# Recurrent branch of a two-block layer on one core: 11 tiles of 126 features in place of 16 of 84, with decays and scans in PSUM

### What does this kernel compute?

```python
def rg_lru(x, w_a, b_a, w_x, b_x, lam):
    xb = x.reshape(bsz, s, RNN_BLOCKS, RNN_BLOCK_W)                    # 16 x 84
    r = jax.nn.sigmoid(jnp.einsum('bsnc,ncd->bsnd', xb, w_a).reshape(bsz, s, D_RNN) + b_a)
    i = jax.nn.sigmoid(jnp.einsum('bsnc,ncd->bsnd', xb, w_x).reshape(bsz, s, D_RNN) + b_x)
    log_a = LRU_C * r * jax.nn.log_sigmoid(lam)
    a = jnp.exp(log_a)
    u = jnp.sqrt(-jnp.expm1(2.0 * log_a)) * (i * x)
...
    return h

def second_block(x, ...):
    h = rms_norm_2(x, norm1_g)
    (rx, rgate, q, kc, vc, ks, vs, kw, vw, nsa_g, mg_rnn, mg_attn) = jnp.split(h @ w_in, splits, axis=-1)
    hr = rg_lru(causal_dwconv(rx, rnn_conv_w, rnn_conv_b), rg_w_a, rg_b_a, rg_w_x, rg_b_x, lru_lambda)
    y_rnn = (hr * jax.nn.gelu(rgate)) @ w_rnn_out
    o = nsa(q, kc, vc, ks, vs, kw, vw, nsa_g, ...)
    x = x + (sigmoid(mg_rnn) * y_rnn + sigmoid(mg_attn) * (o @ w_attn_out)) @ w_out
...
```

### Which lines change?

The 1344 features are packed as 11 tiles of 126 (the last of 84), so that two tiles hold three blocks; the stream drops from 52 to 39 quarters in this branch. The gates become 252x252 block-diagonal matrices over two tiles, six quarters with zeros. Decays go to PSUM banks 3 to 7 (the last tile to SBUF), and the scan writes in place there; the order of tiles, square roots and products follows the banks that the `z2` blocks want, and these wait for them. Of the output projection's parts three have three slots and one has two.

```diff
-RB, RW = 16, 84
-R_BLOCKS = 2 * RB // QUARTERS
+RN = RB * RW
+TW = 3 * RW // 2
+RT_N = -(-RN // TW)
+RG_N = -(-RB // 3)
...
+        PAIR_ORDER = (4, 0, 1, 2, 3)
+        TILE_ORDER = (8, 9, 10, 0, 1, 2, 3, 4, 5, 6, 7)
+        ROOT_ORDER = (slice(8, RT_N), slice(0, 4), slice(4, 8))
+        def decay_bank(p):
+            return 3 if p == 4 else 4 + p
+        def decay_at(n):
+            return PS[0:TW, decay_bank(n // 2), (n % 2) * S:(n % 2 + 1) * S] if n < RT_N - 1 else RX[0:TW, :]
+        def z_bank(i, t):
+            return ((2, 0), (1, 3))[i][t] if i < 2 else 4 + (2 * i + t) % 4
...
-            for i in range(2 * RB):
...
+            for i in range(RT_N):
+                if i >= 8:
+                    pe.wait_ge(sem("conv_done"), i - 3)
+                free_slot("rx", i, feature_major("rx", i, TW, PS[0:TW, x_bank(i), 0:S], norm="n3" if i == 0 else None))
+            for n in range(RT_N):
...
+                for k in range(2):
+                    for i, tile in enumerate(tiles):
+                        last = pe.matmul(PS[0:TW, 4 + n % 4, k * S:(k + 1) * S], w[:, k, o, i, 0:TW], XC[0:TW, tile, :],
+                                         start=(i == 0), stop=(tile == tiles[-1]))
...
+            for i in range(RT_N):
+                if i >= 3:
+                    pe.wait_ge(sem("r_kept"), i - 2)
+                free_slot("ry", i, feature_major("ry", i, TW, PS[0:TW, y_bank(i), 0:S]))
             def z2(i):
-                if i == 0:
-                    pe.wait_ge(sem("rgate_kept"), 2 * RB)
-                elif i >= 2:
+                if i < 2:
+                    pe.wait_ge(sem("r_kept"), RT_N - 1 + i)
+                if 1 <= i < 4:
+                    pe.wait_ge(sem("rec_out"), 2 * i - 1)
+                if i >= 4:
                     pe.wait_ge(sem("z2_kept"), 2 * (i - 1))
-                token_major(f"z{i}", hT, lambda t, o: 4 + (2 * i + t) % 4)
+                token_major(f"z{i}", hT, lambda t, o: z_bank(i, t))
...
+            RO_PARTS = (range(0, 3), range(3, 6), range(6, 9), range(9, RT_N))
             def ro(i):
-                pe.wait_ge(sem("fours_split"), i + 1)
-                token_major(f"ro{i}", hT, lambda t, o: 4 + 2 * t + o, per=1, rows=P, first=(i == 0), last=(i == 3),
-                            inner=D, c0=4 * (i % 2))
+                for n in RO_PARTS[i]:
+                    pe.wait_ge(sem("fours_split"), n // 4 + 1)
...
...
             def decay(n):
-                act.activation(RX[0:RW, n, :], RT[0:RW, n, :], ACT.Exp,
-                               scale=sp[0:RW, 6, n:n + 1]).then_inc(sem("decay_exp"), 1)
+                act.activation(decay_at(n), RT[0:TW, n, :], ACT.Exp,
+                               scale=sp[0:TW, 6, n:n + 1]).then_inc(sem("decay_exp"), 1)
...
-            for j in range(4):
-                link(dve.scalar_tensor_tensor(four(IT, j), four(RX, j), 1.0, four(IT, j), ALU.add, ALU.mult))
-                dve.wait_ge(sem("root_tanh"), j + 1)
-                link(dve.tensor_tensor(four(IT, j), four(IT, j), four(XC, j), ALU.mult))
-                for n in range(4 * j, 4 * j + 4):
-                    ins = dve.tensor_tensor_scan(XC[0:RW, n, :], RX[0:RW, n, :], IT[0:RW, n, :], 0.0, ALU.mult, ALU.add)
+            def lengths(ts):
...
+                a_ = PS[0:TW, decay_bank(ns[0] // 2), :] if len(ns) == 2 else RX[0:TW, :]
+                link(dve.scalar_tensor_tensor(it, a_, 1.0, it, ALU.add, ALU.mult))
+                dve.wait_ge(sem("root_tanh"), [r.start <= ns[0] < r.stop for r in ROOT_ORDER].index(True) + 1)
+                link(dve.tensor_tensor(it, it, xc, ALU.mult))
+                for n in ns:
+                    ins = dve.tensor_tensor_scan(decay_at(n), decay_at(n), IT[0:TW, n, :], 0.0, ALU.mult, ALU.add)
+                link(ins)
+            def recurrent_out(ts):
...
+                dve.tensor_tensor(tiles(XC, ts), h, tiles(RGT, ts), ALU.mult).then_inc(sem("rec_out"), 1)
+            pairs = [slice(2 * p, 2 * p + 2) for p in PAIR_ORDER]
+            for p in (0, 1, 2):
+                lengths(pairs[p])
+            recurrent_out(pairs[0])
+            for p in (3, 4):
+                lengths(pairs[p])
+            for p in (1, 2, 3, 4):
+                recurrent_out(pairs[p])
+            lengths(slice(RT_N - 1, RT_N))
+            recurrent_out(slice(RT_N - 1, RT_N))
```

More of the change, by code:

```diff
@@ L93, in plan @@
     order += [f"u{m}" for m in range(U_BLOCKS)] + [f"v{m}" for m in range(U_BLOCKS)]
-    order += [f"r{i}" for i in range(R_BLOCKS // 2)] + ["rgate"] + [f"r{i}" for i in range(R_BLOCKS // 2, R_BLOCKS)]
+    order += ["rx", "rg", "ry"]
     order += [f"z{i}" for i in range(Z2B)]
-    order += ["cmp"] + [f"ro{i}" for i in range(4)] + ["ao0", "ao1", "oo0", "oo1"]
+    order += ["cmp", "ro", "ao0", "ao1", "oo0", "oo1"]
     for f in range(F_B):
@@ L102 @@
 ORDER = plan()
-AT = {n: i for i, n in enumerate(ORDER)}
-N_QUARTERS = QUARTERS * len(ORDER)
+LENGTH = {n: {"rx": RT_N, "rg": RG_N, "ry": RT_N, "ro": RT_N}.get(n, QUARTERS) for n in ORDER}
+START = dict(zip(ORDER, np.cumsum([0] + [LENGTH[n] for n in ORDER]).tolist()))
+N_QUARTERS = sum(LENGTH.values())
 def quarter_no(name, q):
     if name in PAIRED:
-        return QUARTERS * AT[name] + 2 * q
+        return START[name] + 2 * q
     if name in PAIRED.values():
[L113 to L119, removed]
+        return START[name] - QUARTERS + 2 * q + 1
+    return START[name] + q
+NAME_AT = {quarter_no(n, q): n for n in ORDER for q in range(LENGTH[n])}
+SPLIT = [NAME_AT[b].rstrip("0123456789") in ("in", "pq", "u", "v", "rx", "ry", "z", "ro", "ao", "oo", "fg", "fv",
                                                 "dn") for b in range(N_QUARTERS)]
@@ L252, in build_program @@
         XN2 = take(T, D)
[L253 to L257, removed]
+        RX = take(S)
+        RGT = take(RT_N, S)
+        XC = take(RT_N, S)
+        at_rt = T * Z2W + 704 + T * 48 + T * D + S + 2 * RT_N * S
+        RT = take(RT_N, S)
+        IT = take(RT_N, S)
         GATE_ROWS = slice(96, 96 + GATES // 2)
@@ L421, in _ @@
             small = sem("small_loaded")
-            quarters = a["stream"].rearrange("b q p n -> (b q) p n")
+            quarters = a["stream"]
             def quarter_ap(b):
@@ L770, in _ @@
             transposes("n3", XN2, "norm_scaled", nth_norm("n3", T, T))
[L772 to L788, removed]
@@ L802, in z2 @@
-            def z2(i):
-                if i == 0:
-                    pe.wait_ge(sem("rgate_kept"), 2 * RB)
-                elif i >= 2:
+            for i in range(RT_N):
+                if i >= 8:
+                    pe.wait_ge(sem("conv_done"), i - 3)
+                free_slot("rx", i, feature_major("rx", i, TW, PS[0:TW, x_bank(i), 0:S], norm="n3" if i == 0 else None))
+            for n in range(RT_N):
+                q, o = n // 2, n % 2
+                tiles = [2 * q + i for i in range(2) if 2 * q + i < RT_N]
+                wait_loaded(pe, "rg", q)
+                w = ring[0:TW, quarter_no("rg", q) % RING, :].rearrange("p (k o i n) -> p k o i n", k=2, o=2, i=2)
+                pe.wait_ge(sem("conv_done"), tiles[-1] + 1)
+                if n >= 4:
+                    pe.wait_ge(sem("rgate_kept"), 2 * (n - 3))
+                for k in range(2):
+                    for i, tile in enumerate(tiles):
+                        last = pe.matmul(PS[0:TW, 4 + n % 4, k * S:(k + 1) * S], w[:, k, o, i, 0:TW], XC[0:TW, tile, :],
+                                         start=(i == 0), stop=(tile == tiles[-1]))
+                if n == tiles[-1]:
+                    free_slot("rg", q, last)
+                else:
+                    last.then_inc(sem("rgate_done"), 1)
@@ L840, in _ @@
                 free_slot("cmp", q, last)
+            RO_PARTS = (range(0, 3), range(3, 6), range(6, 9), range(9, RT_N))
             def ro(i):
-                pe.wait_ge(sem("fours_split"), i + 1)
-                token_major(f"ro{i}", hT, lambda t, o: 4 + 2 * t + o, per=1, rows=P, first=(i == 0), last=(i == 3),
-                            inner=D, c0=4 * (i % 2))
+                for n in RO_PARTS[i]:
+                    pe.wait_ge(sem("fours_split"), n // 4 + 1)
+                    wait_quarter("ro", n)
+                    w = slot("ro", n, D)
+                    for t in range(T):
+                        for o in range(T):
+                            ins = product(pe, PS[:, 4 + 2 * t + o, :], hT[:, n % 8, t * P:(t + 1) * P],
+                                          w[:, 0, o * NB:(o + 1) * NB], start=(n == 0), stop=(n == RT_N - 1))
+                    free_slot("ro", n, ins)
             pe.wait_ge(sem("z2_kept"), 2 * Z2B)
@@ L1166, in _ @@
             split_high("n3", lambda c: col("n1", c))
-            for i in range(RB):
-                ahead(f"r{i // QUARTERS}", i % QUARTERS)
+            for i in range(RT_N):
+                ahead("rx", i)
             act.wait_ge(sem("decay_ready"), 1)
-            for n in range(RB):
-                if n % 4 == 3:
```

(169 more changed lines are left out.)

92 lines of the change are left out of this document (36 added, 56 removed).

### What does the profiler show before the change?

How to read it: one execution, slowest core, us unless ns; L and a number is a source line. 1 busy time by engine, 2 the same in 40 slices (tenths; PEclk the granted TensorE clock), 3 DMA queues, 4 the chain that set the end, 5 groups by cost and what they waited for, 6 DMA issues and landing times.

```text
span 1736.8 us, 27719 instructions
## 1 busy us (share of the span) xinstructions
PE 1597.0 (92%) x9959; PEld 1398.7 (81%) x9959; DVE 1170.0 (67%) x1695; ACT 867.8 (50%) x1475; POOL 1153.6 (66%) x468
## 2 busy tenths in 40 slices
PE   1788977999999999999999999899978988899999
PEld 1665536999999999978888888889757756789987
DVE  6564546899937777768888888652995276268760
ACT  1443204555566666645555555559634455354452
POOL 0662005689986666668888888759974821668886
PEclk9899889999999999999999999999989899999999
DMA  7645255455454444445555555546544610445554
GB/s 266 222 150 193 100 218 188 157 181 176 161 184 143 137 143 137 146 141 192 192 194 191 192 193 194 164 159 195 179 136 130 198 61 13 145 146 184 182 183 143
DMA packets 79271, 286.94 MB, mean 165 GB/s; under 512 B 8785, under 2 KB 9297, under 8 KB 79058
## 3 DMA queue, kind: packets, MB, share of 16 engines
q1 hardware_dynamic: 78464, 283.51, 49.1%
q10 hardware_dynamic: 722, 2.27, 0.4%
HBM read 284.70 MB, written 1.05 MB: 165 GB/s over the span
## 4 chain that ended last, share of the span: by engine, by line
PE 77%; DVE 11%; POOL 4%; ACT 3%; issue 3%; DMA 2%; ACTq 0%; SPq 0%; POOLq 0%; DVEq 0%
PE PS L340 22%; PE PS L341 21%; PE PS L342 21%; POOL low L1921 4%; PE PS L338 3%; DVE region L1743 2%; DMA ring<-in_stream 2%; PE PS L719 2%; PE PS L461 1%; PE PS L718 1%; DVE region L1460 1%; PE PS L783 1%; PE PS L551 1%; ACT region L979 1%; DVE region L1747 1%
## 5 line engine op out<-in xcount | busy, mean ns | idle before, releaser
L1921 POOL TENSOR_TENSOR low<-ring,high 128x1024 fp32r<-128x1024 f32 x464 | 1153.4, 2498 | 572.5 <-ACT high L914 572.2
L914 ACT ACTIVATE high<-ring 128x1024 fp32r<-128x1024 f32 x464 | 488.2, 1058 | 438.3 <-PE PS L342 412.8
L340 PE MATMUL PS<-hTh,high 128*128 128x256 f32 (+1 forms) x1728 | 494.1, 286 | 6.1 <-POOL low L1921 4.6
L341 PE MATMUL PS<-hTl,high 128*128 128x256 f32 (+1 forms) x1728 | 489.6, 283 | 0.0
L342 PE MATMUL PS<-hTh,low 128*128 128x256 f32 (+1 forms) x1728 | 489.0, 283 | 0.0
L340 PE MATMUL PS<-high,hTh 128*128 128x512 f32 x960 | 381.7, 398 | 18.2 <-POOL low L1921 14.1
L341 PE MATMUL PS<-low,hTh 128*128 128x512 f32 x960 | 377.8, 394 | 0.0
L342 PE MATMUL PS<-high,hTl 128*128 128x512 f32 x960 | 377.3, 393 | 0.0
L340 PEld LDWEIGHTS PS<-hTh,high 128*128 128x128 f32 (+1 forms) x1728 | 322.9, 187 | 7.9 <-POOL low L1921 3.9
L1691 DVE TENSOR_TENSOR hTl<-region,hTh 128x256 fp32r<-128x256 f32 x128 | 289.2, 2260 | 58.7 <-ACT hTh L1146 58.7
L341 PEld LDWEIGHTS PS<-hTl,high 128*128 128x128 f32 (+1 forms) x1728 | 323.0, 187 | 0.1
(11 more groups left out here) (282 smaller groups left out, 1634.2 us busy)
## 6 DMA issues: line engine op xcount, KB each, us to landing
ring<-in_stream SPq DMA_DIRECT2D x536, 512.0 KB, 3.3
X<-in_x SPq DMA_DIRECT2D x1, 1024.0 KB, 4.9
region<-in_band ACTq DMA_DIRECT2D x1, 1024.0 KB
result<-X SPq DMA_DIRECT2D x4, 256.0 KB, 2.0
region<-in_skeys ACTq DMA_DIRECT2D x1, 512.0 KB
region<-in_consts ACTq DMA_DIRECT2D x1, 352.0 KB, 3.6
region<-in_wpool ACTq DMA_DIRECT2D x1, 256.0 KB
cols<-in_cols SPq DMA_DIRECT2D x1, 228.0 KB, 5.0
```

Source lines behind the costliest of these rows:

```text
L340: pe.matmul(out_, sh, mh, start=start, stop=False, **kw)
L341: pe.matmul(out_, sh, ml, start=False, stop=False, **kw)
L914: act.activation(high[:, b % RING, :], ring[:, b % RING, :], ACT.Copy).then_inc(rounded[b % RING], 1)
L1921: pool.tensor_tensor(low[:, b % RING, :], ring[:, b % RING, :], high[:, b % RING, :].bitcast(F32), ALU.subtract).then_inc(left[b % RING], 1)
```

### How long did it take before?

| | us |
|---|---|
| median of 3 runs | 1739.95 |
| lowest, highest | 1735.2, 1740.91 |
| profiled execution | 1738.6 |
| its span | 1736.8 |
| PE busy in the span | 1597.0 (92%) |
| DVE busy | 1170.0 (67%) |
| ACT busy | 867.8 (50%) |
| POOL busy | 1153.6 (66%) |
| chain that ended last: PE, DVE | 77%, 11% |

### Did it help?

The kernel now needs 2.4% less time.

| | before | after |
|---|---|---|
| median of 3 runs, us | 1739.95 | 1695.35 |
| lowest, highest | 1735.2, 1740.91 | 1695.2, 1699.72 |
| span of the profiled execution | 1736.8 | 1693.4 |
| weight quarters moved in the profile | 536 | 523 |

The changed kernel takes 0.9761 of the time before, 95% interval 0.9728 to 0.9794: 44.6 us less. The two spans differ by 43.4 us. Cut at the same events, they give it back stretch by stretch; the times are starts in the two traces. The first stretch starts with the span, and 0.7 us of its 13.3 came ahead of the branch: VectorE's first product with the gate, ahead of the second block's norm, starts at 1095.40 us before and at 1094.67 after.

What follows compares the result with a forecast made beforehand. The prediction took TensorE as the limit around the change, except for one 10.6 us wait for VectorE. Savings of 13.9, 12.5, 10.6 and 9.5 less 4.3 made 42.2; with about 2 kept back, 1700 us, range 1690 to 1717.

Steps and rivals of the forecast that it cites:

- The two halves: Branch projection on TensorE: 11 quarters in place of 16 in each half, saving 13.9 us in the first, 12.5 in the second.
- The gates: Gate products on TensorE: 42 full fp32 products in place of 32, 18.1 us in place of 13.8, costing 4.3.
- TensorE's wait for the queries: TensorE's wait for the first query transpose, as VectorE finishes the recurrence late: the whole 10.6 us was to go.
- The recurrence: VectorE's chain, decays and results in PSUM: most scans about 0.7 us, some 30 us from near 1188 to near 1220.
- scans of 2.8 us: Case on VectorE: if the recurrence's scans stayed at 2.8 us, the kernel was estimated at 1724 us.
- The output projection: Output projection on TensorE, 11 slots in place of 16: three parts lose one slot each, 8.2 us together; 9.5 in all.
- The last part: Output projection's last part, hidden behind the softmax of the compressed keys except for 1.25 us: about 1.3 us gained.
- the sum of 42.2: Total saving in us: 13.9 and 12.5 (projection), less 4.3 (gates), plus 10.6 (wait) and 9.5 (output projection).
- The 2 us kept back: Allowance of about 2 us, held back from the predicted saving for new hand-overs at the gates.

### Why was the prediction right, and where it missed?

The prediction was 1700 us in a range of 1690 to 1717; the kernel took 1695.35. The mechanisms held in the main; some terms missed, and they missed in both directions.

The main cause of the gain is the shorter projection of the branch, 22 quarters in place of 32, on a TensorE that is full there: in the kernel before it was busy for 44.8 of 44.8 us in the first half and for 45.7 of 45.8 in the second. Putting ten quarters back alone took the kernel from a ratio of 0.976 to 0.978 (two runs) to 0.9922, 24 to 28 us of the 44.6.

The two halves were to save 13.9 and 12.5 us. From the first product of each to the first behind it they saved 12.8 and 12.4. The first fell short in part by the clock: it started at the lower level (1.2 GHz) in both kernels, for 2.0 us after and for 0.7 before. The second came out by luck. The prediction's pace of 2.7 us a quarter gives 13.5 us for five quarters, and not 12.5; the pace was 2.86 us (45.8 for 16), which would have given 14.3. Some 2 us of that did not come: TensorE waited 1.4 us for GpSimd's remainders in the shorter half, and not at all in that half before.

The gates were to cost 4.3 us more on TensorE, for 42 products in place of 32; they cost 4.7.

TensorE's wait for the queries was to go whole, as their norm would wait only for the squares of block 4. (The blocks are the nine of queries, keys, values and merge gates, counted from 0.) The wait went from 10.6 to 3.0 us: after those squares, VectorE still needs 11.2 us (1247.8 to 1259.0) for sums and products, which the prediction left out, and TensorE's block 5 ends 3 us sooner. That step missed by 3.0 us. The stretch still gave 11.2 us, because the blocks also came faster: from the first copy to the fifth, 44.1 us against 46.5, and block 5 took some 1.3 us less. The slower GpSimd is not why: with decays back in SBUF, GpSimd's quarters took 2.84 us in the median instead of 2.42, and blocks 0 to 4 still came in 44.1. In the kernel before, ScalarE waited for weights five times between 1240 and 1264 us, up to 3.3 us; why they were late was not tried. By itself the late recurrence was worth 9.0 us (5.9 to 12.0): so much did the kernel before gain with 12 of its 16 scans left out.

The recurrence went as forecast: start 1187.3 (predicted 1188), 27.5 us long (30), scans in PSUM 0.69 us in the median (0.7). But the prediction held scans of 2.8 us to mean a slower kernel, about 1724 us. That holds neither for the scans as such nor in size. With decays and scans in SBUF, and the waits for PSUM banks dropped, TensorE waited 9.3 us, and the kernel took 1708.45 us, part of which goes with a lower granted clock: its one run at 0.970 took 1699.95, the three at 0.963 to 0.964 took 1708 to 1709. With the products beside them in three groups as well, scans of 2.8 us cost TensorE 3.4 us of wait in place of 3.0, and the kernel took 1691.91 us. PSUM was one way to shorten the chain, fewer instructions were another, and either was enough. The estimate of 1724 kept the bank waits; that kernel was not tried.

The output projection was to save 8.2 us in three parts and 1.3 in the last. Its stretch up to the softmax of the compressed keys shrank by 10.3. Three slots account for 7.7: so much longer was the stretch with the 16 slots put back alone. Most of the rest is the clock: the first 6 us of that stretch ran at a granted 0.50 (1.2 GHz) before and at 1.00 after, though TensorE had waited 1.5 us ahead of it in both; at the lower level one pass starts every 0.43 us in place of 0.23. It is not the change's own: a second run of the changed kernel also began the stretch at the low level, with 0.77 us for its first pass.

The last part gave its 1.3 us where it was forecast: from the first line of that softmax to VectorE's next work 12.38 us passed before and 11.12 after. By the end of the span 0.3 was left, as all behind it took 337.3 us in place of 336.3. TensorE now waits 2.9 us for the softmax, and over the next 20 us its granted clock was 0.66, where it was 0.91 before; with the 16 slots put back it waited 0.2 us, the clock was 0.83, and the rest took 336.5. That the wait brought the lower clock fits these numbers, but no run shows it by itself.

So the sum of 42.2 was close to the 43.4 between the spans by luck, with errors against each other: 3.0 us of wait that stayed, 1.1 that the first half fell short and 1.0 behind the softmax, against 3.7 from the faster blocks and 2.6 from the clock at the output projection, which no term had. The 2 us kept back for hand-overs at the gates were not needed.

### What carries over to other kernels?

Where one engine is full, count its work in that stretch, and take off what it will wait for once it has less to do: five quarters in each half gave 12.8 and 12.4 us, where their pace before makes 13.9 and 14.3. Where another chain ends last, ask what the next thing behind it is, since a wait shrinks only to that. Before moving operands to another memory, look at whether an instruction's time follows its width: here it hardly did (2.78 us for 512 elements, 3.30 for 1024), and making products wider did as much for TensorE as PSUM did. Work that shrinks beside a fixed chain, as the last part of the output projection did, gives only what it had stuck out.

### What did the runs show of the hardware?

VectorE instructions with two operands in SBUF, one behind the other beside GpSimd's subtractions, took about as long each as one of GpSimd's, and hardly more when wider: 2.77 us for a scan over 256 elements, 2.78 for a product over 512, 3.30 over 1024; with GpSimd paused 0.69 us for the product over 512. With one of the two operands in PSUM, scans over 256 and products over 512 took 0.69, and GpSimd's quarter 2.42 us in the median instead of 2.84.

They take turns. In the changed kernel such a product with both operands in SBUF stands between instructions that read PSUM, and four of them ran beside GpSimd, for 1.13, 0.75, 2.57 and 0.73 us. Each ended 0.5 to 0.6 us after the GpSimd instruction that was running when it began, and GpSimd's next one took 2.85 to 2.88 us in place of 2.42. The Trainium skill's page "SBUF — State Buffer", section "Who interferes with whom", calls the port pair that the two engines share an exclusive lock: a VectorE instruction with two SBUF inputs contends with a GpSimd instruction that reads SBUF, and one with at most one SBUF input, outside VectorE's two-port modes, does not. These traces agree, with 2.78 against 0.69 us.
